# Finer waits around the linear attention and the memory attention, a turned tile amid an accumulation group, and an earlier weight split

**Trace summary.** One profiled execution on the slowest core, in us unless ns is written; L12 is line 12 of the kernel. 1 busy time (PEld: TensorE's weight loads), 2 busy tenths in 40 slices (PEclk: granted clock), 3 DMA queues, 4 the chain that ended last, 5 costly groups with the idle time before them and its releaser, 6 DMA issues.

```text
span 2161.6 us, 27950 instructions
## 1 busy us (share of the span) xinstructions
PE 2108.8 (98%) x10736; PEld 1750.1 (81%) x10736; DVE 1173.4 (54%) x1347; ACT 880.9 (41%) x1398; POOL 798.9 (37%) x645
## 2 busy tenths in 40 slices
PE   7999999999999999999999999999999999999997
PEld 7888888888888777778778788878888888888885
DVE  7644444458686345553356544355844444446787
ACT  7433333335444544442323343344533333335444
POOL 1764655565462000000232100001375646556365
PEclk9999999999999999999999999999999999999998
DMA  4332333377454011112232241042242323349644
GB/s 146 103 132 98 117 117 104 111 269 251 137 175 129 11 32 31 31 30 69 69 98 79 108 156 49 20 154 81 66 139 98 117 98 132 102 137 325 186 127 175
DMA packets 138310, 249.08 MB, mean 115 GB/s; under 512 B 11393, under 2 KB 76946, under 8 KB 132546
## 3 DMA queue, kind: packets, MB, share of 16 engines
q1 hardware_dynamic: 138178, 247.29, 35.3%
HBM read 182.18 MB, written 62.98 MB: 113 GB/s over the span
## 4 chain that ended last, share of the span: by engine, by line
PE 59%; issue 13%; POOL 3%; DVE 2%; POOLq 1%; DMA 1%; ACT 1%; SPq 1%; DVEq 0%; ACTq 0%
PE ps L1746 6%; PE ps L1747 6%; PE ps L1748 6%; PE ps L1757 5%; PE ps L1758 5%; PE ps L1759 5%; PE ps L1818 5%; PE ps L1819 5%; PE ps L1820 5%; PE ps L1842 4%; PE ps L1917 1%; PE ps L1903 1%; POOL rs L871 1%; PE ps L1887 1%; PE ps L1888 1%
## 5 line engine op out<-in xcount | busy, mean ns | idle before, releaser
L1746 PE MATMUL ps<-xc,wg 128*128 128x512 f32 x1176 | 457.7, 389 | 2.7 <-issue 2.7
L1748 PE MATMUL ps<-xc,wg 128*128 128x512 f32 x1176 | 457.5, 389 | 0.0
L1747 PE MATMUL ps<-xc,wg 128*128 128x512 f32 x1176 | 457.5, 389 | 0.0
L2403 DVE TENSOR_TENSOR d_op<-d_raw,d_op 128x1024 fp32r<-128x1024 f32 (+1 forms) x154 | 216.2, 1433 | 115.4 <-ACT d_op L1219 114.6
L1746 PEld LDWEIGHTS ps<-xc,wg 128*128 128x128 f32 x1176 | 220.8, 188 | 49.4 <-issue 3.5
L1748 PEld LDWEIGHTS ps<-xc,wg 128*128 128x128 f32 x1176 | 220.8, 188 | 45.8
L1747 PEld LDWEIGHTS ps<-xc,wg 128*128 128x128 f32 x1176 | 220.8, 188 | 45.4
L1757 PE MATMUL ps<-d_op 128*128 128x512 f32 x616 | 240.1, 390 | 0.4 <-DVE d_op L2403 0.3
L1759 PE MATMUL ps<-d_op 128*128 128x512 f32 x616 | 239.7, 389 | 0.0
L1758 PE MATMUL ps<-d_op 128*128 128x512 f32 x616 | 239.7, 389 | 0.0
L1219 ACT ACTIVATE d_op<-d_raw 128x1024 fp32r<-128x1024 f32 (+1 forms) x154 | 140.4, 935 | 188.7 <-DMA d_raw<-in_w_ff_down 67.7
(11 more groups left out here) (344 smaller groups left out, 4076.5 us busy)
## 6 DMA issues: line engine op xcount, KB each, us to landing
w_raw<-in_w_ff_gate SPq DMA_DIRECT2D x22, 1024.0 KB, 6.6
w_raw<-in_w_ff_up SPq DMA_DIRECT2D x22, 1024.0 KB, 5.4
hid_dram<-hid SPq DMA_DIRECT2D x22, 1024.0 KB, 4.6
sums_dram<-h_sums SPq DMA_DIRECT2D x22, 1024.0 KB, 3.9
d_raw<-in_w_ff_down SPq DMA_DIRECT2D x88, 256.0 KB, 5.2
d_raw<-sums_dram SPq DMA_DIRECT2D x88, 256.0 KB, 3.4
d_raw<-hid_dram SPq DMA_DIRECT2D x66, 256.0 KB, 5.0
raw<-in_w_mix_in SPq DMA_DIRECT2D x24, 512.0 KB, 4.1
```

The costliest lines, as they stand in the source:

```text
L1746: mm(acc, hi, x_hi, start=STARTS[q] and k == 0, stop=False, skip_group_check=True)
L1747: mm(acc, hi, x_lo, start=False, stop=False, skip_group_check=True)
L1748: last = mm(acc, lo, x_hi, start=False, stop=k == 3, skip_group_check=True)
L2403: op = ve.tensor_tensor(lo, src, f32(hi), ALU.subtract)
```

**Timings so far.**

| | before |
|---|---|
| time, median of 3 runs | 2162.84 us (2162.45 to 2165.3) |
| profiled execution: its own time, and its span | 2163.31 us, 2161.6 us |
| TensorE matmul busy (PE) | 2108.8 us, 98% of the span |
| VectorE busy (DVE) | 1173.4 us, 54% |
| ScalarE busy (ACT) | 880.9 us, 41% |
| GpSimd busy (POOL) | 798.9 us, 37% |
| granted TensorE clock, mean | 0.992 of full speed |

**Computes.**

```python
y = swiglu(rms_norm(x, g_ff1_pre), w_ff1_gate, w_ff1_up, w_ff1_down)
x = x + 0.5 * rms_norm(y, g_ff1_post)
z = rms_norm(x, g_mix_pre) @ w_mix_in
o_fox = head_rms_norm(forgetting_attention(fq, fk, fv, log_f), g_fox_out)  # 8 heads of 64, from z
o_gla = head_rms_norm(gla_chunked(gq, gk, gv, log_a), g_gla_out)           # 4 heads of 128, from z, chunks of 64
o_gla = o_gla * silu(z[..., OFF_GR:])
x = x + rms_norm(concatenate([o_fox, o_gla]) @ w_mix_out, g_mix_post)
q  = rms_norm(x, g_mem_pre) @ w_mem_q
kv = rms_norm(mem, g_mem_src) @ w_mem_kv
y  = softmax(q @ k.T * 256 ** -0.5) @ v        # 4 heads of 256
x = x + rms_norm(y @ w_mem_o, g_mem_post)
...                                            # the second feed-forward block, the last norm
```

**Change tried.** There are seven edits. The clearing of the masked tile (`SET_ATT`) is no longer waited for ahead of the gate projection. The output projection waits for its split weights piece by piece and for the two halves of a turned tile one by one, in place of waiting for all of them. VectorE splits the first turned half (`low_o(0, 0)`) at the head of step 4. The turn of the last row tile goes into the second memory query group, after four of its eight pieces. The last piece of the memory values signals each of its four banks. The memory rows are loaded ahead of the last row's store, and ScalarE squares them ahead of keeping two query tiles. ScalarE's split of weight item `S_Q + 2` goes from the forget attention's step 1 to ahead of its step 0.

```diff
@@ -818,10 +818,11 @@
             for i in range(NT):
                 if i + 2 < NT:
                     load_row(2, i + 2)
+                if i == NT - 1:
+                    sp.wait_ge(rows_done, NT)
+                    sp.dma_start(mem_rows[:, :, :], mem[0].rearrange("(j p) d -> p j d", p=P)).then_inc(mem_in, 16)
+                    sp.dma_start(mem_gain[:, :], g_mem_src.to_broadcast([P, D])).then_inc(mem_in, 16)
                 send_row(2, i)
-            sp.wait_ge(rows_done, NT)
-            sp.dma_start(mem_rows[:, :, :], mem[0].rearrange("(j p) d -> p j d", p=P)).then_inc(mem_in, 16)
-            sp.dma_start(mem_gain[:, :], g_mem_src.to_broadcast([P, D])).then_inc(mem_in, 16)
             sp.wait_ge(h_row_done, 8 * 2 + NT)
             for n in range(S_MK, S_MK + 2):
                 load_s(n)
@@ -1334,7 +1335,7 @@
                 elif n < S_MK + 3:
                     act.wait_ge(mq_done, mq_event(n - S_MK - 1, 1))
                 elif n < S_MQ2 + 3:
-                    act.wait_ge(mkv_done, n - S_MK - 2)
+                    act.wait_ge(mkv_done, n - S_MK - 2 if n < S_MQ2 + 2 else 19)
                 elif n < S_MO:
                     act.wait_ge(mq_done, mq_event(n - S_MQ2 - 1, 1))
                 else:
@@ -1439,7 +1440,7 @@
                 if p < PAIRS and a in ((1, 3) if p else (1,)):
                     for h in range(2):
                         split_qk(p, a // 2 if p else 1, 1, h)
-                if p < PAIRS and a in (1, 6):
+                if p < PAIRS and a in ((1, 6) if p else (6,)):
                     high_s(S_Q + 2 * p + (2 if a == 1 else 3))
                 if 1 <= g <= FOX_N and FOX_ORDER[(g - 1) % 16][1] >= 4:
                     act.wait_ge(pt_hi, wide(g))
@@ -1585,6 +1586,7 @@
             for h in range(2):
                 split_qk(0, 1, 0, h)
             exponents(1)
+            high_s(S_Q + 2)
             for g in range(FOX_N + 4):
                 attend_fox(g)
 
@@ -1623,10 +1625,10 @@
                     high_s(S_MQ + i - 5)
 
             high_h(2, NT - 1)
+            for j in range(2):
+                square_mem(j)
             for c in range(2):
                 keep_mq(c, 0, 2 + c)
-            for j in range(2):
-                square_mem(j)
             high_s(S_MK)
             keep_mq(0, 1, 0)
             for b in range(4):
@@ -1642,7 +1644,7 @@
                                       scale=1.0 / 16).then_inc(mkv_kept, 1)
             for j in range(2):
                 for h in range(2):
-                    act.wait_ge(mkv_done, 16)
+                    act.wait_ge(mkv_done, 16 + 2 * j + h)
                     sc.activation(mem_v[0][:, j, half(h)], ps[:, 2 * j + h, :], ACT.Copy).then_inc(mkv_kept, 1)
             for n in range(S_MQ2, S_MQ2 + 2):
                 high_s(n)
@@ -2079,18 +2081,22 @@
                     pe.wait_ge(t1_done, before(bd, i - 2) + 1)
                 for h in range(2):
                     for k in range(KT):
-                        if bd == 3 and i == 0 and h == 0:
-                            pe.wait_ge(d_lo_done, S_0 + S_MO + k + 1)
+                        if bd == 2 and h == 0 and k in (0, 4):
+                            pe.wait_ge(o_t_lo, 2 * i + k // 4 + 1)
+                        if i == 0 and h == 0:
+                            pe.wait_ge(d_lo_done, S_0 + (S_MO if bd == 3 else S_OUT) + k + 1)
                         last = three(ps[:, out_bank(bd, i) + h, :], o(k), [w(a, k, h) for a in range(2)],
                                      k == 0, k == KT - 1)
                 last.then_inc(rows_done, 1)
 
-            def mq(c, t, bank):
+            def mq(c, t, bank, last_turn=False):
                 n = mq_item(c)
                 pe.wait_ge(d_lo_done, S_0 + n + 1)
                 pe.wait_ge(h_lo_done, 16 + 8 * (t + 1))
                 w = [mw[(n - S_MQ) % 3][:, a, :] for a in range(2)]
                 for k in range(KT):
+                    if last_turn and k == 4:
+                        turn(2, NT - 1)
                     last = three(ps[:, bank, :], [u[:, tile_of(k)] for u in w],
                                  [h2[:, 4 * t:4 * t + 4, D * a + P * k:D * a + P * k + P] for a in range(2)], k == 0, k == KT - 1)
                 last.then_inc(mq_done, 1)
@@ -2122,7 +2128,8 @@
                     for h in range(2):
                         last = three(ps[:, 2 * j + h, :], [mem_t[a][:, k, tile_of(j)] for a in range(2)],
                                      [mw[(n - S_MQ) % 3][:, a, half(h)] for a in range(2)], k == 0, k == KT - 1)
-                last.then_inc(mkv_done, 1)
+                        if k == KT - 1 or (j, h) == (1, 1):
+                            last.then_inc(mkv_done, 1)
 
             def attend_mem(h):
                 pe.wait_ge(mkv_lo, 4)
@@ -2226,7 +2233,6 @@
             turn_k(1)
             for i in range(1, NT):
                 gv_tile(i)
-            pe.wait_ge(tiles_set, SET_ATT)
             for i in range(NT):
                 gr_tile(i)
                 if i == 1:
@@ -2237,10 +2243,8 @@
                     gla_out(i // 3)
                     gla_first(i // 3 + 1)
             for i in range(NT):
-                pe.wait_ge(o_t_lo, 2 * i + 2)
                 if i + 1 < NT:
                     turn_o(i + 1, 0)
-                pe.wait_ge(d_lo_done, S_0 + S_MQ)
                 out_tile(2, i, lambda k: [t[:, k % 4, :] for t in turned_half(i, k // 4)],
                          lambda a, k, h: (h_hi, h_lo)[a][:, 4 * h:4 * h + 4, tile_of(k)])
                 if i + 1 < NT:
@@ -2252,9 +2256,8 @@
                     if i + 3 < NT:
                         gla_first(i + 3)
 
-            for c in range(2):
-                mq(c, 0, 2 + c)
-            turn(2, NT - 1)
+            mq(0, 0, 2)
+            mq(1, 0, 3, last_turn=True)
             mq(0, 1, 0)
             for b in range(4):
                 turn_mem(b)
@@ -2804,14 +2807,16 @@
                 if i in (1, 4):
                     keep_att(i // 4)
                     next_state(i // 4)
+                if i == 4:
+                    low_o(0, 0)
                 sum_f(i)
                 low_s(S_OUT + i)
                 if i > 0:
                     norm_f(i - 1)
                 if i == 3:
                     sum_g(0)
-                if i in (4, 5):
-                    low_o(0, i - 4)
+                if i == 5:
+                    low_o(0, 1)
             norm_f(NT - 1)
             for i in range(NT):
                 if i + 1 < NT:
```

**Estimate beforehand.** TensorE, busy 98% of the span, was taken to set the end, so its removed stops carry through. Gains summing to 10.0 us, less 1 us for returning waits, gave 2154 us, range 2150.8 to 2158.8 us.

**Outcome.** Run time went down by 0.77%.

| | after |
|---|---|
| time, median of 4 runs | 2145.58 us (2144.51 to 2148.02) |
| kernel before, median of 4 runs beside it | 2162.64 us (2161.84 to 2165.3) |
| ratio after to before | 0.9923, 95% interval 0.9911 to 0.9936 |
| profiled execution: its own time, and its span | 2144.51 us, 2142.8 us |

The account below looks back on a forecast made before the run.

Parts of the forecast that it names:

- the wait for the output weights: At the first output tile, TensorE waited 3.1 us for the last split output weight; waiting per piece gives nearly all back.
- 3.1 + 1.2 + 1.5 + 1.7 + 1.5 + 1.0 = 10.0 us: Sum of expected gains: output weight, GpSimd clearing, turned forget-attention half, last turned tile, value split, early weight split.
- The early weight split: In the forget attention, ScalarE's 1.06 us weight split moves into its 5.56 us idle gap, giving back about 1.0 us.
- the clearing by GpSimd: TensorE's 1.2 us wait for clearing a tile that the gate projection doesn't read: gone.
- the turned half: The 1.5 us wait for the turned forget-attention half, while VectorE did other work first: gone with the split ahead.
- the last turned tile: Before the next query projection, 1.7 us for this tile's split; the turn, 12 matmuls earlier, is covered by those.
- the value banks: The 1.5 us wait for the value split ends, as each bank is released by itself, up to nine matmuls earlier.
- the one for the exponential: In the forget attention, TensorE waited 1.5 us for an exponential behind ScalarE's weight split; moving it gives about 1.0 us.
- The 1 us taken off for waits that come back: Deduction of 1 us for waits returning elsewhere: memory rows normalized only just in time, or VectorE's reordered queue.
- The feared just-in-time memory rows: Memory rows now normalized only just in time, one of two named places for the 1 us of returning waits.
- The strongest way to no gain: ScalarE and VectorE, splitting in order, block on the earlier half and memory rows' load, returning the time: about 2162 us.

**Why the prediction was wrong, point by point.**

The prediction was 2154 us with a range of 2150.8 to 2158.8; the kernel took 2145.58 us, 17.1 us less than before where 9 were forecast. The direction was right, and the waits that the edits aimed at went away as forecast. The sum was too small.

**Main cause of the outcome: stops of TensorE went, and at two places they had cost twice, once as idle time and once as a slower clock behind them.** The profiled executions show 10.4 us less idle time of TensorE, about the 10.0 us that the forecast had added up, and on top 8.4 us less busy time for the same matmuls. Of these 8.4 us, 2.8 us fell away behind the wait for the output weights and 2.9 us at the start of the forget attention, as the same matmuls there ran at full clock and no longer at half. That the stop brought the slow clock is shown for the output weights: with that wait kept and only filled with 13 needless matmuls, the kernel got faster by 2.5 us (0.9 to 4.8), and the granted clock stayed at 1.00 where it had been 0.50. For the forget attention no such filler was run, and the traces alone speak for it.

**The step that failed** is the sum itself, "3.1 + 1.2 + 1.5 + 1.7 + 1.5 + 1.0 = 10.0 us": it priced every wait by its idle time alone and put the clock behind it at nothing. Two terms were mis-sized. The wait for the output weights, counted as 3.1 us, gave 5.0 us when it alone was removed (3.0 to 7.6, so this run by itself doesn't exclude 3.1). The early weight split, counted as 1.0 us, gave 3.7 us alone (1.5 to 5.4). With the old wait and the late split both put back, the changed kernel lost 8.2 us (about 5 to 10.5), against the 4.1 us counted for them. The profile before had the sign of it, a mean granted clock of 0.992, and the prediction didn't ask where in the span the rest was lost.

**The waits themselves** came out as forecast. The list of TensorE's waits no longer has those for the last output weight (3.1 us), the clearing by GpSimd (1.2 us), the turned half (1.5 us), the last turned tile (1.7 us) and the value banks (1.5 us); the one for the exponential fell from 1.5 to 0.4 us. The changed kernel with the piecewise wait for the output weights and the early split undone, so with the rest alone, took 2153.73 us, 8.9 us below the kernel before (6 to 12 us by its interval), where the forecast had 5.9 us for the rest. Its profile shows 7.6 us less idle time than before: beside the four waits, small ones went that the forecast hadn't counted.

**The 1 us taken off for waits that come back** was about right in size, but not in place, so that is luck: a 0.9 us wait for turned probabilities at the early split is new, and it was neither of the two that were named. It was outweighed by small waits that the prediction hadn't counted and that went too: 0.8 us for GpSimd's part of a weight split, 0.5 us for a turned half, 0.3 us for the memory rows. The feared just-in-time memory rows didn't become a wait.

**The strongest way to no gain**, that ScalarE and VectorE block on earlier work and hand the time back, did not happen: apart from that 0.9 us no line of the list of TensorE's waits grew by more than 0.3 us.

What stays open: the two places make 5.7 of the 8.4 us of busy time in the profiled executions. The clock differs also where the two kernels are alike. At the very start it was at 0.50 from 20 us on before and at 1.00 after, and behind the same two 1.5 us waits of the last memory head it was 0.54 before and 1.00 after. Ahead of the forget attention it went the other way: from 722 to 726 and from 726 to 730 us it was 1.00 and 0.57 before, and 0.65 and 0.50 after. Nothing shows that these are owed to the change, and one run speaks against it for the memory head: with the early split alone, and nothing changed in the memory attention, the clock was at 1.00 behind those two waits too. The other edits were not run one by one.

**What to carry to other kernels.**

Where TensorE sets the end, price a stop by its idle time and by the matmuls behind it: look at their spacing and at the granted clock right after the wait, and count what they would take at full clock. Several short stops close together were followed by the same fall here as one long one, so look at the stretch and not only at the longest wait in the list. A wait that can't be removed may be worth filling with work, even needless work: here that gave 2.5 us, with 13 full matmuls that ended just before the wait did.

**What the runs showed of the hardware that was not expected.**

A stop of 3.12 us was followed by half the clock each time. In the three kernels' profiles that have it (the kernel before, the one with the early split alone, the one with both edits undone) the matmuls behind it start 0.43 us apart, and in the three where it is gone or filled they start 0.23 us apart.

Shorter stops were followed by it too. At the start of the forget attention before, TensorE stopped for 0.33, 1.45 and 0.77 us between 764 and 769 us, and from 770 us on the clock was at 0.50. It fell there in all four profiles with the split at its old place (the third stop was 0.6 to 1.0 us), and in neither of the two with the early split, where the stops were 0.33, 0.38 and 0.9 us.

The levels seen are 0.50 and 1.00 of full speed, 1.2 and 2.4 GHz; values in between are stretches that hold both. The Trainium skill ("TensorE: Matmul & The Clock Gate", Part 1: The HAM clock gate) says that TensorE's clock has these two levels and follows how busy the engine has been. The traces agree behind stops: the clock fell behind the 3.12 us stop, and with that stop filled it did not. The same part of the Trainium skill gives start-to-start times of 426.7 and 215.7 ns for 512 columns. At half clock the traces agree, with 0.43 us; at full clock the 0.23 us here are some 5% more.

The clock fell without a stop, too. Ahead of the forget attention TensorE runs 32 matmuls of 17 partitions and 128 columns (17*128 in the list, where the large ones have 128*128), with no idle time on either side:

```profile
721.84 3.83 PE L1850 MATMUL ps<-w_g,gate_low 17*128 17x128 f32 x32
```

In all six kernels' profiles the clock fell during them or within about 1 us behind them (before, it was 0.57 from 726 to 730 us), while the profile counts TensorE as busy throughout. No run tested why. So a filler of such small matmuls may not hold the clock up; the one that was run had 128 partitions and 512 columns.

Nor does the clock fall behind every such stop in every execution. Behind the last memory head's two waits of 1.5 us it fell in four of the six kernels' profiles. Before, they were followed by this stretch (the third number from the right is the granted clock):

```profile
1409.00:1412.00 3.00, 2.99 (x12) 2.71 (x13) 1.69 (x3) 1.16 (x3) 0.00 (x0) 0.54 0.02 5
```

After, with the same two waits ahead of it, by this:

```profile
1391.00:1394.00 3.00, 2.87 (x16) 2.33 (x17) 2.38 (x5) 1.85 (x3) 0.00 (x0) 1.00 0.03 5
```

The spread of one kernel's times goes with the clock as well: of the 23 runs of the kernel before, the six with a mean clock of 0.991 took 2164.3 to 2164.9 us, and the four with 0.995 took 2158.8 to 2160.8 us.
